# Two of four convolution tiles as products of four delayed copies of 32 channels, on quarters of the output

## What was changed

Tiles 2 and 3 are convolved by TensorE alone. For each quarter `g` of a tile (32 channels) a tile `ZR` holds four copies of the 32 rows of `z`, one above another, delayed by 0 to 3 positions and with zeros ahead. One product of a stacked 128x32 matrix then does four taps of 32 channels; eight such products, each reading `ZR` four positions earlier, do all of them, and the four quarters write to four groups of 32 output partitions. The copies are made by 16 transfers for each tile, issued by the queue that loads the weights. ScalarE makes 32 stacked matrices of 128x32 for each tile instead of the diagonals. VectorE's taps of tile 3 and its add are gone. Both convolutions are issued by TensorE behind the value rows and ahead of the transposes of the softmax, and the split of one weight chunk moves behind the softmax on ScalarE and VectorE.

```diff
 # TensorE
 def taps(m):
-    first = OWN if m == 3 else 0
-    b = take("taps", l, m, until=[(v_tap if first else a_att, "conv", l, m)])
-    pe.wait_ge(*v_att("z", l, m))
-    for s in range(first, 31):
-        pe.wait_ge(*a_att("diag", l, m, s))
-        tm = mm(b[:, s:S], DG[m][s], Z[:, m, 0:S - s], s == first, s == 30)
-        if s == 30:
-            tm.then_inc(*p_att.up(("taps", l, m)))
-        yield
+    b = take("taps", l, m, until=[(a_att, "conv", l, m)])
+    pe.wait_ge(s_zr[m - 2], 256 * (l + 1))
+    pe.wait_ge(*a_att("stack", l, m))
+    for n in range(8):
+        for g in range(4):
+            tm = mm(b[32 * g:32 * g + 32, 0:S], STK[m - 2][:, 4 * n + g, :],
+                    ZR[m - 2][:, g, ZPAD - 4 * n:ZPAD - 4 * n + S], n == 0, n == 7)
+    tm.then_inc(*p_att.up(("taps", l, m)))
...
-third = taps(2)
-for _ in range(5):
-    next(third)
-held.add(BANK["taps", l, 2])
...
-for _ in third:
-    pass
-held.discard(BANK["taps", l, 2])
 rows_of(2, bv, (1,))
 for i in range(2):
     held.discard(BANK["rows", l, 2, i])
+taps(2)
+taps(3)
...
-for _ in taps(3):
-    pass
 for k in range(4):
     norm_tile(N["cln", l], k)

 # ScalarE
-def diagonals(m, lo, hi):
+def stacked(m, lo, hi):
     a.wait_ge(s_vec, 16)
-    a.wait_ge(*ready_h(("rms0", l), 7))
+    a.wait_ge(*v_tap("rows32", l))
     a.wait_ge(*p_w("w_in2", l, 0, 1))
-    for s in range(lo, hi):
-        a.activation(DG[m][s], ident, ACT.Copy, scale=W(f"conv_w{l}", 31 * m + 30 - s)).then_inc(
-            *a_att.up(("diag", l, m, s)))
+    for n in range(lo, hi):
+        a.activation(STK[m - 2][:, n, :], rows32, ACT.Copy, scale=W(f"conv_s{l}", 32 * (m - 2) + n)).then_inc(
+            *a_att.up(("stack", l, m)))
...
-diagonals(3, 28, 31)
 soften((0, 1, 2))
+stacked(3, 24, 32)
+soften((3, 4, 5))
 ahead(CH["w_in2", l, 9])
-soften((3, 4, 5))
 convolved(2)
+convolved(3)

 # VectorE
+v.reduce_sum(rows32, ident.rearrange("p (r j) -> p j r", r=4), AX_X).then_inc(*v_tap.up(("rows32", l)))
...
 soften((0, 1, 2))
-ahead(CH["w_in2", l, 9])
 soften((3, 4, 5))
 ends[5]()
 convolve(62)
-for _ in taps((3, OWN)):
-    pass
+ahead(CH["w_in2", l, 9])
 ahead(CH["w_out2", l, 0])
-v.wait_ge(*p_att("taps", l, 3))
-v.wait_ge(*v_tap("tap", l, 3, OWN - 1))
-v.tensor_tensor(CA[:, 3, OWN:S], CA[:, 3, OWN:S], PS[BANK["taps", l, 3]][:, OWN:S], ALU.add).then_inc(
-    *v_tap.up(("conv", l, 3)))

 # SyncE, which issues the weight loads
+def delayed_rows(l, m):
+    sp.wait_ge(*g_pad("zrow", l))
+    sp.wait_ge(*v_att("z", l, m))
+    for r in range(4):
+        for g in range(4):
+            sp.dma_start(ZR[m - 2][32 * r:32 * r + 32, g, ZPAD + r:ZPAD + S],
+                         Z[32 * g:32 * g + 32, m, 0:S - r]).then_inc(s_zr[m - 2], 16)
...
+    for l in range(DEPTH):
+        if n == CH["w_in2", l, 9]:
+            delayed_rows(l, 2)
+        elif n == CH["w_out2", l, 1]:
+            delayed_rows(l, 3)
```

More of the change, by code:

```diff
@@ L33 @@
 TAPS = 8
-OWN = 15
+ZPAD = 28
+ZROW = 288
 CST = {}
@@ L53 @@
                 (f"ln2_g{_l}", 8), (f"ln2_b{_l}", 8), (f"w_fconv{_l}", 3 * NJ), (f"b_fconv{_l}", NJ),
-                (f"b_ada{_l}", 48), (f"nmix{_l}", 8), (f"nffn{_l}", 8), (f"conv_w{_l}", 124), (f"conv_b{_l}", 4),
+                (f"b_ada{_l}", 48), (f"nmix{_l}", 8), (f"nffn{_l}", 8), (f"conv_w{_l}", 62), (f"conv_s{_l}", 64), (f"conv_b{_l}", 4),
                 (f"cln_g{_l}", 4), (f"cln_b{_l}", 4), (f"qn_g{_l}", 1), (f"kn_g{_l}", 1)]
@@ L208, in build @@
         s_bias = [sem(f"bias_in_{i}") for i in range(DEPTH)]
+        s_zr = [sem(f"delayed_rows_{i}") for i in range(2)]
         s_moe = sem("moe_lo")
@@ L411, in build @@
         rest = ar.get((AREN - ar.at) // 128, 128)
[L413 to L416, removed]
+        ZR = [flat(rest[:, :, :])[:, 4 * ZROW * i:4 * ZROW * i + 4 * ZROW].rearrange("p (g t) -> p g t", g=4) for i in range(2)]
+        rows32 = flat(rest[:, :, :])[:, 8 * ZROW:8 * ZROW + 32]
+        STK = [flat(hT[:, :, :])[:, 1024 * i:1024 * i + 1024].rearrange("p (n j) -> p n j", j=32) for i in range(2)]
         QT = flat(XC[:, :, :]).rearrange("p (i c) -> p i c", i=4)
@@ L468, in conv_made @@
         def conv_made(l, m):
-            return a_att("conv", l, m) if m == 2 else v_tap("conv", l, m)
+            return a_att("conv", l, m) if m >= 2 else v_tap("conv", l, m)
         def squared(s, k):
@@ L1331, in act_program @@
                     gate(c)
-                    diagonals(2, 8 * c, 8 * c + 8)
+                    stacked(2, 8 * c, 8 * c + 8)
                 ahead(CH["w_in2", l, 4])
-                diagonals(2, 24, 31)
+                stacked(2, 24, 32)
                 ahead(CH["w_in2", l, 5])
-                diagonals(3, OWN, 20)
+                stacked(3, 0, 8)
                 squares(0)
                 gate(3)
-                diagonals(3, 20, 24)
+                stacked(3, 8, 16)
                 ahead(CH["w_in2", l, 6])
                 unit_heads(0)
-                diagonals(3, 24, 28)
+                stacked(3, 16, 24)
                 ahead(CH["w_in2", l, 7])
@@ L2010, in pool_program @@
                 g.dma_start(S2, t["bias2"][l].rearrange("p (u c) -> p u c", u=6)).then_inc(s_bias[l], 16)
+                for z in ZR:
+                    g.memset(z[:, :, 0:ZPAD + 4], 0.0).then_inc(*g_pad.up(("zrow", l)))
         def sp_program(sp):
@@ L2593, in vectors @@
         put(f"nffn{l}", cols(x["norm_ffn_g_2"][l]))
-        put(f"conv_w{l}", x["conv_w_2"][l][:, 0, :].reshape(31, 4, 128).transpose(2, 1, 0).reshape(128, 124))
+        by_tile = x["conv_w_2"][l][:, 0, :].reshape(31, 4, 128)
+        put(f"conv_w{l}", by_tile[:, 0:2].transpose(2, 1, 0).reshape(128, 62))
+        late = np.zeros((32, 2, 128), np.float32)
+        late[:31] = by_tile[::-1, 2:4]
+        put(f"conv_s{l}", late.reshape(8, 4, 2, 4, 32).transpose(1, 4, 2, 0, 3).reshape(128, 64))
         put(f"conv_b{l}", cols(x["conv_b_2"][l]))
```

## The program it belongs to

```python
def conformer_conv(u, conv_w, conv_b, ln_g, ln_b):
    a, g = jnp.split(u, 2, axis=-1)
    z = a * jax.nn.sigmoid(g)                       # 256 positions x 512 channels
    z = lax.conv_general_dilated(                   # each channel by itself, 31 taps, causal
        z, conv_w, window_strides=(1,), padding=[(CONV_WIDTH - 1, 0)],
        dimension_numbers=("NWC", "WIO", "NWC"),
        feature_group_count=D_CONV) + conv_b
    z = layernorm(z, ln_g, ln_b)
    return jax.nn.silu(z)

y_conv = conformer_conv(u_conv, ...)
y_att = chunk_band_attention(q, k, v, ...)
y = jnp.concatenate([y_conv, y_att], axis=-1) @ w_out
```

## Where the time went without the edit

| | |
|---|---|
| time, median of 3 (lowest, highest) | 2130.28 us (2125.10, 2131.87) |
| the profiled execution's own time, span | 2127.84 us, 2126.0 us |
| TensorE (PE) busy | 2084.3 us, 98% |
| VectorE (DVE) busy | 1777.8 us, 84% |
| ScalarE (ACT) busy | 1368.8 us, 64% |
| mean granted TensorE clock | 0.995 of full |
| chain that ended last | PE 83%, DVE 12%, ACT 3%, issue 1%, DMA 1% |
| products at L505 in the chain | 37% |
| weight halves on VectorE (L1429) in the chain | 3% |
| convolution taps on VectorE (L1831) in the chain | 2%; 148 of them take 437/468/485 ns (least, median, most) |
| diagonals on ScalarE (L1296) | 94, about 390 ns each |

### Profiler output for the unedited kernel

One profiled execution on the slowest core, in us unless ns is written; L12 is line 12 of the kernel. 1 busy time (PEld: TensorE's weight loads), 2 busy tenths in 40 slices (PEclk: granted clock), 3 DMA queues, 4 the chain that ended last, 5 costly groups with the idle time before them and its releaser, 6 DMA issues.

```text
span 2126.0 us, 31094 instructions
## 1 busy us (share of the span) xinstructions
PE 2084.3 (98%) x12662; PEld 1846.6 (87%) x12662; DVE 1777.8 (84%) x2301; ACT 1368.8 (64%) x1929; POOL 2.6 (0%) x17
## 2 busy tenths in 40 slices
PE   9999999999999999999999999999999999999998
PEld 8899999889998889999887888888888888888886
DVE  6789886779887977777978998898988989899997
ACT  4655544655546664446667777777777777777775
POOL 0000000000000000000000000000000000000000
PEclk9999999999999999999999999999999999999999
DMA  5358783348784318776318999999998999999994
GB/s 195 141 192 284 236 300 113 143 168 286 246 303 154 139 60 307 257 273 217 137 60 332 365 366 350 347 356 367 362 352 346 358 373 358 349 345 366 365 369 179
DMA packets 89427, 574.87 MB, mean 270 GB/s; under 512 B 10048, under 2 KB 10048, under 8 KB 31040
## 3 DMA queue, kind: packets, MB, share of 16 engines
q1 hardware_dynamic: 87984, 566.89, 71.8%
q0 software_dynamic: 288, 3.15, 0.4%
q10 hardware_dynamic: 1008, 2.79, 0.3%
HBM read 571.75 MB, written 1.05 MB: 269 GB/s over the span
## 4 chain that ended last, share of the span: by engine, by line
PE 83%; DVE 12%; ACT 3%; issue 1%; DMA 1%; DVEq 0%; SPq 0%; ACTq 0%
PE bank L2084 45%; PE bank L505 37%; DVE wlo L1429 3%; DVE arena L1831 2%; PE bank L2142 1%; DVE RSTD L1497 1%; ACT whi L1041 0%; DMA ring<-in_w_in 0%; DMA xT<-in_xT 0%; DVE arena L1565 0%; ACT arena L1327 0%; DVE XC L1506 0%; ACT HH L1096 0%; DVE arena L1562 0%; DVE XC L1486 0%
## 5 line engine op out<-in xcount | busy, mean ns | idle before, releaser
L1429 DVE TENSOR_TENSOR wlo<-ring,whi 128x1024 fp32r<-128x1024 f32 (+1 forms) x766 | 871.3, 1175 | 109.7 <-ACT whi L1041 106.9
L1041 ACT ACTIVATE whi<-ring 128x1024 fp32r<-128x1024 f32 (+1 forms) x766 | 759.3, 1021 | 184.4 <-PE bank L505 102.9
L505 PE MATMUL bank<-HH,whi 128*128 128x256 f32 x1536 | 436.2, 284 | 6.5 <-DVE wlo L1429 4.5
L505 PE MATMUL bank<-HL,whi 128*128 128x256 f32 x1536 | 429.6, 280 | 0.0
L505 PE MATMUL bank<-HH,wlo 128*128 128x256 f32 x1536 | 429.6, 280 | 0.0
L505 PEld LDWEIGHTS bank<-HH,whi 128*128 128x128 f32 x1536 | 288.5, 188 | 11.9 <-DVE wlo L1429 5.1
L505 PEld LDWEIGHTS bank<-HL,whi 128*128 128x128 f32 x1536 | 290.5, 189 | 0.9 <-issue 0.5
L505 PEld LDWEIGHTS bank<-HH,wlo 128*128 128x128 f32 x1536 | 290.9, 189 | 0.0
L1429 DVE TENSOR_TENSOR extra_lo<-ring,extra_hi 128x1024 fp32r<-128x1024 f32 x224 | 264.3, 1220 | 14.7 <-ACT extra_hi L1041 14.4
L1041 ACT ACTIVATE extra_hi<-ring 128x1024 fp32r<-128x1024 f32 x224 | 229.8, 1061 | 41.1 <-PE bank L2084 41.1
L2084 PE MATMUL bank<-whi,xg 128*128 128x512 f32 x672 | 220.6, 396 | 0.0
(11 more groups left out here) (294 smaller groups left out, 3490.1 us busy)
## 6 DMA issues: line engine op xcount, KB each, us to landing
ring<-in_moe_gate SPq DMA_DIRECT2D x112, 1024.0 KB, 5.6
ring<-in_moe_up SPq DMA_DIRECT2D x112, 1024.0 KB, 6.7
ring<-in_moe_down SPq DMA_DIRECT2D x112, 1024.0 KB, 5.8
side<-in_w_ada SPq DMA_DIRECT2D x96, 512.0 KB, 4.1
ring<-in_w_up SPq DMA_DIRECT2D x44, 1024.0 KB, 4.9
ring<-in_w_in SPq DMA_DIRECT2D x32, 1024.0 KB, 5.0
ring<-in_w_down SPq DMA_DIRECT2D x32, 704.0 KB, 4.8
ring<-in_ffn_gu SPq DMA_DIRECT2D x22, 1024.0 KB, 4.8
```

Of the source, the lines that this page charges most:

```text
L505: return pe.matmul(out, lhsT, rhs, start=start, stop=stop, skip_group_check=True)
L1041: a.activation(hi, part, ACT.Copy).then_inc(*made.up(("hi", n, i)))
L1429: v.tensor_tensor(lo, part, hi.bitcast(F32), ALU.subtract).then_inc(*done.up(("lo", n, i)))
```

## Expected

VectorE was taken to start the second mixers' convolution norm, with ScalarE limiting the saving once the taps go. 4 to 5 us in each of two layers, 9 in all, gave 2121 us, range 2110 to 2134.

## On the chip

Run time stayed within half a per cent, down by 0.47%.

The changed kernel took 2118.80 us (median of four; 2116.86 to 2120.59), the kernel before 2130.11 us (median of four; 2125.10 to 2131.87). The ratio is 0.9953, with a 95% interval from 0.9934 to 0.9972: about 10 us faster, between 6 and 14; the two medians lie 11.3 us apart.

What follows compares the result with a forecast made beforehand.

Steps and rivals of the forecast that it cites:

- nearly fourfold overlap: TensorE's convolution products on output quarters: 32 in 3.5 to 5 us, so 8 to 10 us for both tiles instead of 18.
- The softmax ends some 4.5 us earlier.: Second mixers' softmax: 3.7 us from weights moved behind it, about 1 from scores no longer queued behind five taps.
- ScalarE decides what is left: Behind the softmax, VectorE must wait before the norm for ScalarE's next weights; the rest of 7.15 us of taps is lost.
- at about 748.5 us instead of 752.8: End of VectorE's next weight halves ahead of the convolution's norm: 4 to 5 us earlier in each of two layers.
- The gain stays: Behind the norm, the routed stage starts earlier by the same time, so 9 us in all remain.
- The forecast's way to the other side: TensorE's quarters don't overlap: 64 products take 26 us where 18 stood, ahead of attention transposes; about 2146 us; slower had 0.18.
- The 32 row copies: Delayed copies read by TensorE's products: they have some 20 us before they are needed.

## Afterwards

### Why the prediction came out as it did

**Main cause.** The time fell because the convolution's norm, which stands between the mixer's softmax and its output product, starts 6.0 us earlier in each of the two layers: 27.0 us instead of 33.1 behind a common mark, TensorE's second transposes of queries and keys. Of these 12.1 us, 10.8 are still there when the output product's first result is added (42.76 and 42.89 us behind the mark instead of 48.23). Three things carry this together, and for each a kernel without it was run:

- *Products on different quarters overlap.* The prediction expected nearly fourfold overlap, read off the attention products that alternate between two halves, with 8 to 10 us for 64 products; they took 7.11 us, 0.11 us each, where a product whose neighbours write the same quarter takes 0.43: 3.9 times the rate. The same products ordered quarter by quarter took 21.98 us and the kernel 2146.2 us.
- *VectorE's taps are gone.* With 16 taps done again for nothing on VectorE and all else as changed, the norm started 3.5 us later and the kernel took 0.9987 of the time before instead of 0.9953.
- *One weight split moved out of the softmax.* With it put back the norm started 4.5 us later, and the kernel took 0.9989. Of these 4.5 us, 2.7 are not what moving the split gained: in the changed kernel it stands behind the stacked matrices, which made VectorE wait 1.7 us longer than in the kernel before, and the attention copies took 1.0 us longer. So the two effects add up to more than the whole.

The 6.0 us can be read off the two traces: the softmax starts 1.3 us earlier, is 3.7 us shorter by the moved split, and from its last exponential to the norm 9.9 us pass instead of 10.9.

Handing the taps to TensorE in the old form, 31 diagonals behind the transposes of the softmax, made the kernel slower (1.0063): VectorE then waited 8.67 us for TensorE.

**The steps, one by one.**

- *TensorE's products: nearly fourfold overlap, 8 to 10 us for both tiles.* The overlap was right (3.9), and 7.11 us a little less than said; twice the forecast's own 3.5 to 5 us for 32 products would have been 7 to 10.
- *"The softmax ends some 4.5 us earlier."* Its last exponential ended 5.0 us earlier from the mark (17.1 us instead of 22.1). The figure was composed of 3.7 us for the moved split and about 1 us for the scores. The first was right: the wait of 1.30 us and the halves of 2.36 us are gone from the softmax. The second was a little small: VectorE's first operation on the scores starts 3.29 us behind the mark instead of 4.60, 1.3 us earlier.
- *ScalarE decides what is left.* The forecast said that VectorE would wait for ScalarE's next weight halves before the norm. It did, for 4.27 us. Making those halves first moved the wait to another engine and left the end of the first layer's stage where it was (42.93 instead of 42.76 us); the second layer's came 1.4 us earlier.
- *VectorE's weight halves end "at about 748.5 us instead of 752.8", 4 to 5 us per layer.* This is the mis-sized term: 6.0 us per layer. Half a microsecond is the softmax. 0.8 us is the stretch from the last exponential to the end of VectorE's halves, which I put at 10.8 us (748.5 less 737.7, the last exponential's end of before, 742.2, moved by 4.5) and which took 10.0 us (740.53 to 750.49). And 0.3 us is the add of the fourth tile, which stood between these halves and the norm and which the forecast left out.
- *"The gain stays", 9 us in all.* Here a loss was left out. From the norm's start to its first use of the sums (VectorE's `RSTD<-bank,RS`) 6.07 and 6.16 us passed instead of 5.52 and 5.51: 1.2 us in both layers given back. Most of it goes with TensorE's clock: TensorE has less to do, stands still for 2.88 us ahead of the norm's sums (2.52 us in the second layer), and makes part of them at half clock. The windows show it, the changed kernel first (stretch and its length, TensorE's busy time and count, granted clock, DMA share, GB/s):

```profile
750.00:752.00 2.00, 0.00 (x0) 0.91 0.23 37
752.00:754.00 2.00, 1.92 (x5) 0.50 0.92 365
754.00:756.00 2.00, 2.00 (x8) 0.74 0.30 127
```

and the kernel before at the same place:

```profile
754.00:756.00 2.00, 2.00 (x21) 1.00 0.80 303
```

  The second layer of the kernel with the products quarter by quarter shows what the gap costs without the clock. TensorE stood still there for 2.54 us at the same place, the clock stayed at 1.00, and from the norm's start to the first use of the sums 5.51 us passed, as in the kernel before:

```profile
1092.00:1094.00 2.00, 0.00 (x0) 1.00 0.27 33
1094.00:1096.00 2.00, 1.96 (x8) 1.00 0.77 299
```

  So the second layer's 0.65 us are the clock's. Of the first layer's 0.55 us, 0.35 are VectorE's own: ahead of its first add of the norm (751.60 us) it stood still for 0.46 us instead of 0.10, and only the other 0.2 us are spent in waiting for TensorE's sums. The same pause stands in the first layer of three of the four experiments on the changed kernel and in none of the second layers; its cause stays open.

  The Trainium skill, in "TensorE: Matmul & The Clock Gate", section "What's actually happening", says that the gate passes pulses by how busy TensorE has been recently. The traces agree that far: from the mark to the output product, in both layers of all seven traces, the granted clock was 0.50 only in and behind stretches in which TensorE stood still for over 2 us. But of two gaps of about 2.5 us one was followed by 0.50 and one was not.

The gain of 6.0 and the loss of 0.6 us per layer make 10.8 us at the output products; the timed runs say 10, between 6 and 14. The two profiled spans differ by less, 7.3 us (2126.0 and 2118.7), since the rest of the kernel was not the same in these two executions: up to the first mark the changed kernel took 3.3 us more, between the layers 1.2 us less, behind the second layer 1.4 us more. Among the five experiments' traces these stretches differ by as much, so the change isn't their cause. The forecast of 9 us lay close in part by luck, because the mis-sized gain and the missing loss pull opposite ways.

The forecast's way to the other side was that the quarters don't overlap: 26 us of products where 18 stood, 2146 us. The kernel with the products quarter by quarter took 2146.2 us, but with 21.98 us of products, and by the forecast's own sum that would have been some 8 us less. So the agreement to the microsecond is luck. Of the 18 us only the third tile's 12 stood ahead of the transposes of the softmax; the fourth tile's 6.5 ran beside VectorE's taps.

The 32 row copies cost nothing visible: the products that read them started without an idle time before them. The forecast gave them some 20 us; the second 16 were issued by 721.4 us, 13 us before the products at 734.48.

### What to carry to other kernels

When small products can be laid on different groups of output partitions, the order matters as much as the shape: neighbours must write different groups, or the overlap is lost (7.1 against 22.0 us here). When work is taken from one engine between two joint points, add up what every other engine has to do there; here the second busiest, ScalarE, set the gain, and a new order of its work mostly moved the wait. And a busy engine that is made idle for some microseconds can come back at a lower clock, which belongs in the sum; it cost about 0.8 us of 12.1 here.

### What the runs showed of the hardware

- Four output quarters at once gave 3.9 times the rate of one after another (0.111 against 0.432 us per float32 product of 128x32 weights with 256 columns). The Trainium skill, "TensorEngine Tiling (Array Packing)", section "Performance Considerations", puts 32 columns of weights at fourfold tiling, an upper bound by its table in "Overview"; the trace comes close to that bound.
- With the products ordered so that eight neighbours write the same quarter, the average was 0.343 us per product, since records of two quarters still overlap where one quarter follows another.
- TensorE's clock was 0.50, that is 1.2 GHz of 2.4, behind idle gaps of 2.88 us (changed kernel), 3.18 us (ScalarE's halves made first) and 6.05 us (VectorE's taps done again), and stayed at 1.00 behind one of 1.19 us in the kernel before. The length of the gap alone doesn't decide: in the second layer the changed kernel's clock fell 0.6 us after TensorE had taken up work behind a gap of 2.52 us, and with the products quarter by quarter it stayed at 1.00 behind one of 2.54 us. Behind the gap of 6.05 us it was 0.50 from 749 to 755 us, with TensorE at work:

```profile
749.00:751.00 2.00, 1.97 (x5) 0.50 0.99 418
751.00:753.00 2.00, 2.00 (x6) 0.50 0.56 225
753.00:755.00 2.00, 2.00 (x8) 0.50 0.00 0
```

- Transposes run at half clock too: 18 records took 2.34 us at full clock and 4.10 us behind a gap of 3.18 us, with the granted clock at 0.50.
- Issuing 16 small copies within the core's memory kept the issuing queue for 10.5 us, 0.66 us each. Its timeline in the changed kernel:

```profile
699.40 10.54 SPq L2031 DMA_DIRECT2D arena<-arena  x16
...
711.32 10.06 SPq L2031 DMA_DIRECT2D arena<-arena  x16
```

  These are 20.6 us per layer in which the queue issues no weights; here no engine of the mixers was seen waiting for that.
